# Key norm of an RWKV-7 stage on TensorE: sums and broadcast by a 32-wide selector

**Profiler page.** One profiled execution on the slowest core, in us unless ns is written; L12 is line 12 of the kernel. 1 busy time (PEld: TensorE's weight loads), 2 busy tenths in 40 slices (PEclk: granted clock), 3 DMA queues, 4 the chain that ended last, 5 costly groups with the idle time before them and its releaser, 6 DMA issues.

```text
span 3183.4 us, 78599 instructions; the slowest of 8 cores (3089.9 to 3183.4 us)
## 1 busy us (share of the span) xinstructions
PE 2620.1 (82%) x32568; PEld 1859.6 (58%) x32568; DVE 1090.3 (34%) x1715; ACT 879.1 (28%) x1787; POOL 1072.4 (34%) x1253
## 2 busy tenths in 40 slices
PE   2778888999988889898857998994358873998998
PEld 2768777878877778787743444442235541444444
DVE  1254555554445555555310100100146651101111
ACT  1212333323223333332103212220145542222321
POOL 2353434443344444443014223240022222341431
PEclk7668787977789998887658999997678986999999
DMA  9212000000000000004018202129933246102011
GB/s 129 51 70 45 23 22 22 23 2 22 22 23 23 23 23 22 23 16 81 16 44 164 70 27 74 54 40 181 70 54 106 88 87 145 41 30 77 24 67 47
DMA packets 68270, 172.63 MB, mean 54 GB/s; under 512 B 31504, under 2 KB 33040, under 8 KB 62288
## 3 DMA queue, kind: packets, MB, share of 16 engines
q1 hardware_dynamic: 61440, 119.89, 15.4%
q0 software_dynamic: 6480, 47.71, 9.2%
HBM read 176.64 MB, written 38.65 MB: 68 GB/s over the span
## 4 chain that ended last, share of the span: by engine, by line
PE 66%; DVE 9%; issue 9%; DMA 6%; POOL 3%; SPq 3%; ACT 2%; another core or an unknown queue 1%; DVEq 0%; POOLq 0%; ACTq 0%
PE ps L1559 15%; PE ps L1572 14%; PE ps L1038 7%; PE ps L485 6%; PE ps L1172 3%; PE ps L1206 2%; PE ps L1215 2%; DMA xn<-xm 2%; PE ps L1419 2%; PE ps L1232 2%; PE ps L961 2%; PE ps L1185 1%; DMA EPs<-st_pool 1%; DVE xc L2101 1%
## 5 line engine op out<-in xcount | busy, mean ns | idle before, releaser
L1572 PE MATMUL ps<-w,act 128*128 128x512 bf16 (+1 forms) x2176 | 482.2, 383 | 1.3 <-POOL act L1684 1.3
L1559 PE MATMUL ps<-hTm,w 128*128 128x512 bf16 (+1 forms) x2560 | 469.1, 345 | 7.4 <-ACT rt L1606 2.8
L1684 POOL TENSOR_TENSOR act<-rt 128x512 bf16<-128x512 f32 (+1 forms) x320 | 287.0, 901 | 301.6 <-ACT rt L1606 300.9
L1559 PEld LDWEIGHTS ps<-hTm,w 128*128 128x128 bf16 x2560 | 220.2, 99 | 255.8 <-issue 16.4
L1572 PEld LDWEIGHTS ps<-w,act 128*128 128x128 bf16 (+1 forms) x2176 | 214.3, 99 | 254.7 <-issue 7.4
L1606 ACT ACTIVATE rt<-ps 128x512 f32<-128x512 f32 (+1 forms) x320 | 166.8, 522 | 419.0 <-PE ps L1559 389.9
L485 PE MATMUL ps<-hT,w_in 128*128 128x128 bf16 (+1 forms) x2992 | 216.1, 239 | 10.0 <-DMA w_in<-w_in_e 6.7
L1741 DVE SCALAR_TENSOR_TENSOR hm<-xn,sm,gff 128x1024 bf16<-128x1024 f32 (+1 forms) x34 | 43.6, 1282 | 495.2 <-POOL sm L1693 495.2
L485 PEld LDWEIGHTS ps<-hT,w_in 128*128 128x128 bf16 x2992 | 195.5, 110 | 22.1 <-issue 13.7
L1691 POOL TENSOR_SCALAR sm<-sm 128x1 f32<-128x1 f32 (+1 forms) x85 | 18.6, 219 | 529.2 <-ACT junkm L1624 212.9
L1038 PE MATMUL ps<-slotB 64*64 64x64 f32 (+1 forms) x3864 | 148.5, 259 | 41.8 <-DVE slotB L1137 30.8
(11 more groups left out here) (269 smaller groups left out, 5113.0 us busy)
## 6 DMA issues: line engine op xcount, KB each, us to landing
w<-ff_w POOLq DMA_DIRECT2D x32, 1024.0 KB, 30.5
xn<-xm SPq DMA_DIRECT2D x32, 512.0 KB, 5.5
xr<-xm SPq DMA_DIRECT2D x32, 512.0 KB, 4.4
xm<-xd SPq DMA_DIRECT2D x33, 256.0 KB, 3.9
xa<-xe SPq DMA_DIRECT2D x16, 512.0 KB, 3.9
xd<-xe SPq DMA_DIRECT2D x16, 512.0 KB, 3.8
xm<-xr SPq DMA_DIRECT2D x16, 512.0 KB, 3.0
xno<-xm SPq DMA_DIRECT2D x16, 512.0 KB, 7.0
```

Of the source, the lines that this page charges most:

```text
L1559: ins = e.matmul(K.ps[bank][:, 0:n], m.W1[l][:, o:o + 128], hT[:, k * 512:k * 512 + n], start=k == 0, stop=k == 7)
L1572: ins = e.matmul(K.ps[banks[hh]][0:b.n, :], m.act[:, f * 512 + x * 128:f * 512 + x * 128 + b.n], m.W2[l][:, f * 1024 + hh * 512:f * 1024 + ...
L1684: q.then_inc(e.tensor_tensor(m.act[:, f * 512:f * 512 + b.cols], rt, rt, ALU.mult), "act", l, k3)
```

**Timings so far.**

- time, median of 3 runs: 3175.73 us (3170.63 to 3301.56)
- profiled execution: time / span of its slowest core: 3184.96 us / 3183.4 us
- spans of the cores in it: 3089.9 to 3183.4 us, granted clock 0.841 to 0.864
- PE, PEld busy: 2620.1 us (82%), 1859.6 us (58%)
- DVE, ACT, POOL busy: 1090.3 us (34%), 879.1 us (28%), 1072.4 us (34%)

**Reference program.**

```python
    hs = lambda t: t.reshape(B, T, RWKV_HEADS, RWKV_HEAD_DIM)
    kk = hs(k * k_k)
    kk = kk / jnp.maximum(jnp.sqrt(jnp.sum(kk * kk, -1, keepdims=True)), 1e-12)
    ...
    def step(S, inp):
        r_t, k_t, v_t, w_t, kk_t, a_t = inp
        Sk = jnp.einsum('bhvk,bhk->bhv', S, kk_t)
        S = (S * w_t[:, :, None, :] - Sk[..., None] * (kk_t * a_t)[:, :, None, :]
             + v_t[..., None] * k_t[:, :, None, :])
```

**Modification.** The sums of squares are taken with a 32-column selector as weights and T5 as the moving operand, so that they come out with tokens along the columns: rows 0 and 1 of a group of 32 PSUM partitions hold the two heads of three blocks, and the two halves of the blocks go to partitions 0 to 31 and 32 to 63. DVE clamps and inverts 64 x 3n elements in `rs2`. The broadcast back to 128 channels takes 32 rows of a second selector as weights and `rs2` as the moving operand. ACT's copy into XU and the waits for it are gone. The selectors are a new constant of 128 x 160, loaded with the others; the constant `rms` is cut to the 192 columns in use.

```diff
@@ pe_a2
-    for j in range(6):
-        ins = e.matmul(K.ps[b][0:n, 2 * j:2 * j + 2], m.T5[:, j * n:(j + 1) * n], m.cols("hm"), start=True, stop=True)
+    for jj in range(3):
+        for hj in range(2):
+            j = 3 * hj + jj
+            ins = e.matmul(K.ps[b][32 * hj:32 * hj + 32, jj * n:(jj + 1) * n], m.sel[:, 128:160], m.T5[:, j * n:(j + 1) * n],
+                           start=True, stop=True)
     q.then_inc(ins, "ssk", i)
-    for hj in range(2):
-        yield
-        q.wait_ge("rsb", i)
-        b = K.ra.take(q, "bc", (i, hj), ("kkn", (i, hj)))
-        for jj in range(3):
-            j = 3 * hj + jj
-            ins = e.matmul(K.ps[b][:, jj * n:(jj + 1) * n],
-                           m.XU[0:n, j * 128:(j + 1) * 128], m.ident[0:n, 0:n],
+    yield
+    q.wait_ge("rsk", i)
+    bb = [K.ra.take(q, "bc", (i, hj), ("kkn", (i, hj))) for hj in range(2)]
+    for jj in range(3):
+        for hj in range(2):
+            rows = slice(32 * hj, 32 * hj + 32)
+            ins = e.matmul(K.ps[bb[hj]][:, jj * n:(jj + 1) * n], m.sel[rows, 0:128], m.rs2[rows, jj * n:(jj + 1) * n],
                            start=True, stop=True)
-        q.then_inc(ins, "bc", i, hj)
+            if jj == 2:
+                q.then_inc(ins, "bc", i, hj)
@@ act_a2
-    yield
-    q.wait_ge("rsk", i)
-    if i > 2:
-        q.wait_ge("o7", i - 2, 1)
-    rs3 = K.smc(RS2, 12, 0, n).unsqueeze(2).broadcast_to([n, 12, 64])
-    q.then_inc(e.activation(m.XU[0:n, :].rearrange("p (h x) -> p h x", x=64), rs3, AF.Copy), "rsb", i)
@@ dve_a2
     if i > 0:
-        q.wait_ge("rsb", i - 1)
-    q.then_inc(e.tensor_scalar(K.smc(MXC, 12, 0, n), K.bk("ssk", i)[0:n, 0:12], 1e-24, None, ALU.max), "mx", i)
+        q.wait_ge("bc", i - 1, 1)
+    q.then_inc(e.tensor_scalar(m.rs2[0:64, 0:3 * n], K.bk("ssk", i)[0:64, 0:3 * n], 1e-24, None, ALU.max), "mx", i)
     q.wait_ge("mx", i)
-    q.then_inc(e.reciprocal(K.smc(RS2, 12, 0, n), K.smc(MXC, 12, 0, n)), "rsk", i)
+    q.then_inc(e.reciprocal(m.rs2[0:64, 0:3 * n], m.rs2[0:64, 0:3 * n]), "rsk", i)
@@ act_c, dve_c (before the writes of XU, each)
-        if i + 1 < NT:
-            q.wait_ge("bc", i + 1, 1)
@@ _host_consts
+    sel = np.zeros((128, 160), np.float32)
+    sel[:, 0:128] = (p[:, None] % 32) == (p[None, :] // 64)
+    sel[:, 128:130] = hm
```

More of the change, by code:

```diff
@@ L215, in even @@
         self.rm = new("rm", 384)
-        self.rms = new("rms", 384)
+        self.rms = new("rms", 192)
         self.invc0 = new("invc0", 256)
@@ L267, in even @@
         self.pc = new("pc", 136)
+        self.sel = new("sel", 160)
+        self.rs2 = new("rs2", 384)
         self.even_end = c[0]
@@ L346 @@
     "act_a": (-9.12, 6.28, 8.10, 11.18, 14.67, 15.81, 18.97, 20.06),
-    "act_a2": (18.25, 21.78, 21.78, 26.65, 30.03, 31.22, 33.10, 39.03, 40.10, 40.30, 40.30),
+    "act_a2": (18.25, 21.78, 21.78, 26.65, 30.03, 31.22, 39.03, 40.10, 40.30, 40.30),
     "act_b": (62.63, 69.89, 73.50, 75.97, 75.97, 75.97, 76.00, 79.15, 79.78, 79.96, 80.03, 80.03, 81.77, 82.38, 86.12, 86.27, 86.49, 86.49,
@@ L359 @@
              14.04, 15.57, 16.79, 16.79),
-    "pe_a2": (21.29, 21.76, 25.29, 28.04, 28.27, 29.35, 38.94, 39.28, 39.89),
+    "pe_a2": (21.29, 21.76, 25.29, 28.27, 29.35, 38.94, 39.28, 39.89),
     "pe_b": (59.63, 63.79, 64.81, 64.81, 65.11, 66.21, 66.22, 66.22, 66.58),
@@ L373 @@
     "act_a": (-339.58, -308.76, -290.93, -189.26, -171.22, -101.63, -37.64, -37.64),
-    "act_a2": (-41.33, -5.08, 18.45, 18.45, 18.45, 18.45, 30.68, 38.19, 38.19, 40.48, 41.01),
+    "act_a2": (-41.33, -5.08, 18.45, 18.45, 18.45, 18.45, 38.19, 38.19, 40.48, 41.01),
     "act_b": (45.21, 65.43, 65.81, 70.01),
@@ L384 @@
              -816.98, -816.98, -782.72, -752.74, -734.95, -712.39, -709.26, -585.50, -582.12, -559.68, -478.89),
-    "pe_a2": (-444.38, -375.14, -211.63, -146.06, -108.91, -92.46, -92.46, -88.39, -79.93),
+    "pe_a2": (-444.38, -375.14, -211.63, -108.91, -92.46, -92.46, -88.39, -79.93),
     "pe_b": (-49.59, 4.02, 45.65, 46.22, 46.89),
@@ L456, in smc @@
         return self.m.sm[p0:p1, c0:c0 + n]
-SS, RSE, RS, MXC, RS2, OM, NM, OV, GRE, GR, BON = 0, 2, 4, 8, 20, 32, 44, 56, 68, 80, 92
+SS, RSE, RS, OM, NM, OV, GRE, GR, BON = 0, 2, 4, 32, 44, 56, 68, 80, 92
 BNS, MV, LNE, LNR = 128, 140, 148, 152
@@ L2240, in sp_o2 @@
         q.then_inc_dma(e.dma_start(out=dr["xm3"][r:r + b.tn, :], in_=m.xro[u % 2][0:b.tn, :]), "xmo%d" % (u % 2), u)
-C2 = ("mg", "mgs", "mp", "mps", "rm", "rms", "invc0", "waw2", "gw2", "poolw", "gng", "gnb")
+C2 = ("mg", "mgs", "mp", "mps", "rm", "rms", "invc0", "waw2", "gw2", "poolw", "gng", "gnb", "sel")
 def sp_start(q, K):
@@ L2256, in sp_start @@
         t = {"mg": m.mg, "mgs": m.mgs, "mp": m.mp, "mps": m.mps, "rm": m.rm, "rms": m.rms, "invc0": m.invc0, "waw2": m.waw2,
-             "gw2": m.gw2, "poolw": m.poolw, "gng": m.gng, "gnb": m.gnb}[nm]
+             "gw2": m.gw2, "poolw": m.poolw, "gng": m.gng, "gnb": m.gnb, "sel": m.sel}[nm]
         q.then_inc_dma(e.dma_start(out=t[:, :], in_=dr[nm]), "c2")
@@ L2478 @@
     "ident": [128, 128], "pcol": [128, NPC], "mg": [128, 256], "mgs": [128, 128], "mp": [128, 64], "mps": [128, 64], "rm": [128, 384],
-    "rms": [128, 384], "invc0": [128, 256], "waw2": [128, 768], "gw2": [128, 768], "poolw": [128, 256], "gng": [128, 768], "gnb": [128, 768],
+    "rms": [128, 192], "invc0": [128, 256], "waw2": [128, 768], "gw2": [128, 768], "poolw": [128, 256], "gng": [128, 768], "gnb": [128, 768],
     "lng": [128, 512], "lnb": [128, 512], "wmT": [128, 512], "wmS": [128, 256], "wmk": [128, 128], "wx_bd": [128, 512], "wa_bd": [128, 512],
-    "bs": [128, 8],
+    "bs": [128, 8], "sel": [128, 160],
 }
@@ L2584, in _host_consts @@
     c["rm"] = rm
-    rm = np.ones((128, 384), np.float32)
+    rm = np.ones((128, 192), np.float32)
     rm[:, 0::4] = 0.0
@@ L2594, in _host_consts @@
     c["invc0"] = inv0.reshape(128, 256)
+    p = np.arange(128)
+    sel = np.zeros((128, 160), np.float32)
+    sel[:, 0:128] = (p[:, None] % 32) == (p[None, :] // 64)
+    sel[:, 128:130] = hm
+    c["sel"] = sel
     c["waw2"] = np.concatenate([inp["rwkv_w_w2"][0], inp["rwkv_a_w2"][0]], 0)
```

**Estimate beforehand.** It took TensorE to bound the even layer, except where it waits for DVE's late evictions before the inversion levels. Tiles losing 0.8 us and others gaining 1.3 us gave +6 - 4, about +2 us; forecast no change, 3178 us, range 3142 to 3212.

**Effect.** Slower: a run takes 1.1% more time than it did.

| | before | after |
|---|---|---|
| comparable executions | 3170.63, 3175.73, 3176.52 us | 3207.74, 3210.31 us |
| ratio of these to before | | 1.0109, 95% interval 1.008 to 1.0139 |
| the same pair on a second chip | 3176.09 to 3218.12 us (thirteen) | 3189.9 to 3219.6 us (five), ratio 1.0052, 1.0014 to 1.0091 |
| profiled execution: slowest core's span | 3183.4 us | 3208.8 us |
| start of the last matmul of the even layer's output projection, mean of 8 cores | 1630.5 us | 1652.5 us |

Two further executions after the change took 3428.07 and 3457.53 us, with one die (four of the cores) at a granted clock of 0.74 to 0.78; such executions are left out here and in the experiments, and these two lift the bare median to 3319.19 us.

A forecast was written before the change was run, and what follows sets the result against it.

The forecast's parts named there:

- The cost of the reciprocal: DVE's inversion in the key norm: 0.23 us for 12 elements, about 2.4 us for 384 at some 6 ns each.
- TensorE's saving: Key norm on TensorE: 1.3 us saved on sums of squares, broadcast from 1.6 to about 1.0; about 1.9 us a tile.
- as lying ahead of the wait: Of TensorE's 1.9 us a tile, 1.3 counted before its wait for DVE's late evictions at the inversion levels.
- 0.5 us of slack in DVE: Idle time on DVE behind the key norm, counted as absorbing 0.5 us of its 2.6 us of added work.
- DVE's delay reaches TensorE ... for half of the 16 full tiles: Even layer: +0.8 us a tile in half the 16 full tiles, -1.3 us for some others; +6 - 4 us.
- the forecast's own 0.8 us a tile: Net loss in a tile where DVE's delay reaches TensorE: -1.3 + 2.6 - 0.5 = +0.8 us.
- The strongest way to a gain: Reciprocal on DVE at other operations' rate, 0.55 us: DVE pays 0.7, 1.5 us a tile gained, 3150 us; no separate chance.
- ACT's copy (0.84 us) would bring nothing: ACT's 0.84 us copy in the key norm goes, but the DVE product after it seldom waited; no gain counted.

**Why the prediction held in its range and missed in its sum.**

The main cause of the loss is the reciprocal on DVE. It grew from 12 to 384 elements a partition and takes 2.55 us a tile, where it took 0.23 us. It stands in a piece of DVE's work that has little room: from the clamp to the eviction that the inversion levels wait for, DVE took 7.4 to 8.3 us before, of which at most 0.8 us were gaps, and takes 10.1 us in every tile after. That is 2.4 us more, 38 us over 16 tiles, against a loss of 15 to 35 us. With the reciprocal replaced by a multiplication of the same size (0.35 us; the inversion is left out) the kernel took 0.9992 times the time of before (0.9932 to 1.0052); with such a reciprocal added to the kernel before it took 1.0152 times (1.0046 to 1.0259), or 1.0114 (1.0036 to 1.0192) when it delayed nothing but DVE's later work. The change as a whole measured 1.0109 on one chip and 1.0052 on another.

Point by point:

- The cost of the reciprocal was forecast from its 12-element row at about 6 ns an element, 2.4 us. Measured: 2.55 us; the clamp was forecast at 0.55 us and took 0.54 us. This step held, with some luck: the 6 ns came from a difference of 0.07 us between two different operations. The Trainium skill, VectorE: DVE Perf Modes, section "First, the fixed hardware budget", describes the reciprocal as an iterative divide with a repeat count of 8. The trace fits an operation that repeats: 2.55 us against 0.35 us for a multiplication of the same 384 elements a partition.
- TensorE's saving was forecast at 1.9 us a tile. Measured: sums and broadcast together took 62.3 us before and 34.7 us after (mean of eight cores, 17 tiles), 1.6 us a tile. The split was off: 0.9 us came from the sums, not 1.3, because the 2.7 us a tile that the forecast took for them was that of one core in a stretch at the lower clock; the mean was 1.9 us.
- The forecast took 1.3 us a tile of this saving "as lying ahead of the wait", that is, as won for the time, and subtracted it beside 0.5 us of slack in DVE. This was too much, and it is the first step that failed. Of the 2.7 us that DVE has to do in addition, 2.4 us went through to the eviction that the inversion levels wait for; its gaps on the way shrank only from 0.4 to 0.2 us. By the even layer's end the changed kernel was 22 us behind, 1.4 us a tile, so that TensorE's gain and everything else gave back about 1.0 us a tile and not 1.8. The rest became waits: with the multiplication in the reciprocal's place, where TensorE's key norm is as cheap and DVE has only 0.5 us a tile more work than before, the waits of TensorE rose from 122.5 to 143.4 us in 1200 us (mean of eight cores) and the time stayed. From the other side, with every matmul of the key norm issued twice, 30 us more work cost 9 us, give or take some 14. What the saving is worth when DVE carries no extra work stays open: with clamp and scaling in one operation of 0.54 us, close to the 0.39 us of before, two executions averaged 10 us less than before. The Trainium skill, TensorEngine Tiling (Array Packing), section "PSUM Bottleneck", warns that a faster TensorE leaves the evacuation of PSUM as it was and may make it the bottleneck. Here the trace agrees: with the multiplication, the wait for one masked gram tile stood at 21 us in 1200 us (mean of eight cores) where it had been at most 0.4 us. The cheaper key norm isn't the only reason for it, since the gram matmuls ahead of that wait also ran 17 us faster at a higher granted clock (0.87 against 0.66).
- "DVE's delay reaches TensorE ... for half of the 16 full tiles" is the second step that failed, and by size the larger: the forecast's own 0.8 us a tile for all 16 tiles, with nothing subtracted for the others, would have been 13 us. In the window of 250 to 1450 us, which holds the key norms of 13 tiles, all 13 broadcasts waited for the reciprocal, and the first inversion level waited for its gram tile as often. The forecast took the share from the 18 waits for evictions in the kernel before; it was DVE's gaps behind the clamp, under 1 us in every tile, that decided it.
- The strongest way to a gain, a reciprocal at the rate of the other operations, was priced at 1.5 us a tile, 3150 us. The terms of the forecast give less, 1.3 - (0.7 - 0.5) = 1.1 us, or about 3158 us. The run with the multiplication is this case, and its mean was 2 us below that of the kernel before.
- That ACT's copy (0.84 us) would bring nothing fits the same two executions near the time of before, in which it is gone too. It was not tried by itself.

Both failed steps err in the same direction, so the sum came to +2 us (3178 us) where 15 to 35 us were measured. The range up to 3212 us held the time of 3208 to 3210 us by little, and that is a matter of its width and not of the sum.

**What to carry to other kernels.**

Reshaping a reduction so that its result lies along the free axis moves work from the number of partitions into the elements of each partition: multiply that number by the cost per element of every operation on the result, the inversion above all, and use its own row for it, since one operation can cost several times another of the same shape (here 2.55 us against 0.35 us). Before a saving on the busiest engine is counted, find which engine releases it behind the saving; where that one works almost without a gap, what it is given in addition counts in every tile (here 2.4 us, 38 us in all, as an upper bound for the loss), and much of the saving becomes waits. With the inversion in place, the least work on this DVE stretch was the old form, 12 elements on 128 partitions. And compare the clock of unchanged instructions as well: a group can gain or lose more by it than by the change.

**What the runs showed of the hardware.**

- The reciprocal on VectorE costs time per element of a partition: 0.23 us for 128x12, 2.55 us for 64x384, 6.2 ns for each of the 372 elements more; a multiplication of 64x384 from SBUF took 0.35 us, the clamp of 64x384 from PSUM 0.54 us.
- A weight load of 128 rows by 32 fp32 columns took a median of 110 ns (one record), 128 rows by 128 columns 192 ns, and 32 rows by 128 columns 187 ns: here columns counted, rows hardly.
- The records of the broadcast's matmuls are as long alone as before (270 against 275 ns), but with weights of 32 rows, alternating between two groups of rows, the 204 records occupied TensorE for 17.5 us instead of 29.8 us (mean of eight cores). Which part the alternation has in this was not separated.
- The same 792 records of gram matmuls occupied TensorE for 82.1 us at a mean granted clock of 0.66 and for 64.9 us at 0.88, while the mean over 1200 us stayed (0.846 and 0.840): what a stretch costs depends on where the slow stretches of the clock fall.
